# Reordering mixing, routing and top-k pieces between the row gathers of a hybrid attention and expert layer

**Profile.** One profiled execution on the slowest core, in us unless ns is written; L12 is line 12 of the kernel. 1 busy time (PEld: TensorE's weight loads), 2 busy tenths in 40 slices (PEclk: granted clock), 3 DMA queues, 4 the chain that ended last, 5 costly groups with the idle time before them and its releaser, 6 DMA issues. The chain is left out here.

```text
span 3487.3 us, 36754 instructions
## 1 busy us (share of the span) xinstructions
PE 2092.9 (60%) x11089; PEld 1160.8 (33%) x11089; DVE 2148.2 (62%) x6671; ACT 360.4 (10%) x649; POOL 2085.5 (60%) x2078
## 2 busy tenths in 40 slices
PE   6899967746746666565756475646664333433365
PEld 4665744624524533242414142414241000100011
DVE  3343477774687788568856885688567664554400
ACT  2232120110011010001000110011000000000000
POOL 1000045557654677677766776777677777777765
PEclk9999978868767767786878687868785665565578
DMA  8614279979977899999999999999999999999998
GB/s 275 181 47 130 66 250 337 312 274 344 385 256 262 344 364 408 403 409 385 405 405 407 377 403 407 404 382 409 409 409 387 404 401 409 396 409 409 409 395 337
DMA packets 418957, 1203.40 MB, mean 345 GB/s; under 512 B 63345, under 2 KB 139970, under 8 KB 416834
## 3 DMA queue, kind: packets, MB, share of 16 engines
q0 software_dynamic: 294912, 1073.87, 79.0%
q1 hardware_dynamic: 41842, 83.00, 6.5%
q10 hardware_dynamic: 82000, 44.08, 4.6%
HBM read 1179.80 MB, written 21.00 MB: 344 GB/s over the span
## 5 line engine op out<-in xcount | busy, mean ns | idle before, releaser
L1023 POOL DMA_INDIRECT U<-in_expert_u,eidx x1024 | 1051.2, 1027 | 493.1 <-issue 277.8
L2131 DVE CUSTOM_DVE_ANT_0 U<-U,h1c 128x512 f32<-128x512 f32 x1368 | 875.2, 690 | 559.7 <-DMA U<-in_expert_u,eidx 526.8
L1380 PE MATMUL bank<-V,ZH 128*32 128x512 f32 x3200 | 592.4, 878 | 729.0 <-DMA V<-in_expert_v,eidxT 708.0
L1032 POOL DMA_INDIRECT V<-in_expert_v,eidxT x704 | 709.3, 1007 | 296.4 <-issue 199.7
L1380 PEld LDWEIGHTS bank<-V,ZH 128*32 128x32 f32 x3200 | 119.3, 139 | 1081.1 <-issue 1079.0
L2120 DVE CUSTOM_DVE_ANT_0 U<-U,h1c 128x1024 f32<-128x1024 f32 x256 | 304.2, 1225 | 81.7 <-DMA U<-in_expert_u,eidx 64.9
L317 PE MATMUL bank<-V,U 128*128 128x387 f32 (+2 forms) x896 | 266.5, 456 | 12.7 <-PEq L315 12.6
L1054 POOL COPY eidx<-eidx_n 128x128 uint32<-128x128 uint32 x8 | 3.2, 397 | 408.1 <-POOLq L1053 408.1
L1380 PE MATMUL bank<-arena,ZH 128*32 128x512 f32 x512 | 114.2, 1041 | 219.0 <-DMA arena<-in_expert_v,eidxT 219.0
L1197 PE MATMUL bank<-arena,wq 128*128 128x128 f32 x1856 | 233.2, 282 | 9.9 <-PEq L1192 8.6
L1197 PEld LDWEIGHTS bank<-arena,wq 128*128 128x128 f32 x1856 | 222.6, 197 | 26.4 <-issue 26.1
(11 more groups left out here) (305 smaller groups left out, 2834.0 us busy)
## 6 DMA issues: line engine op xcount, KB each, us to landing
arena<-in_w_out SPq DMA_DIRECT2D x56, 512.0 KB, 7.5
U<-in_w_in ACTq DMA_DIRECT2D x36, 512.0 KB, 3.9
U<-in_expert_u,eidx POOLq DMA_INDIRECT x1024, 9.4
V<-in_expert_v,eidxT POOLq DMA_INDIRECT x800
raw<-proj_dram SPq DMA_DIRECT2D x8, 1344.0 KB, 36.4
wq<-in_w_query SPq DMA_DIRECT2D x4, 2048.0 KB, 15.5
proj_dram<-U ACTq DMA_DIRECT2D x33, 192.0 KB, 1.9
arena<-in_w_query SPq DMA_DIRECT2D x6, 1024.0 KB, 8.7
```

Source lines behind the costliest of these rows:

```text
L1023: pool.indirect_dma_start(U[:, c % NU, :], None, expert_u[0], rows(ap=eidx[:, e, c:c + 1], axis=0)).then_inc(g_u[c % NU], 16)
L1032: pool.indirect_dma_start(v_rows[r][:, c % 4, :], None, expert_v[0], rows(ap=eidxT[:, e, token:token + 1], axis=0)).then_inc(g_v[2 * r + c ...
L1380: last = nc.tensor.matmul(acc_ps[NSTEP * j:NSTEP * j + NSTEP, 512 * n:512 * n + 512], Zb[:, at - i:at - i + NSTEP], buf[j][:, 512 * n:512 ...
L2131: ins = nc.vector.tensor_tensor_reduce(out=U[:, c % NU, lo:lo + D // 2], in0=U[:, c % NU, lo:lo + D // 2], in1=rows[:, lo:lo + D // 2], sc ...
```

**Old kernel.**

| what | value |
|---|---|
| time, median of 3 runs | 3495.71 us (3489.96 to 3500.26) |
| time of the profiled execution | 3489.38 us |
| its span | 3487.3 us |
| TensorE matmul busy | 2092.9 us (60%) |
| VectorE busy | 2148.2 us (62%) |
| GpSimd busy | 2085.5 us (60%) |
| ScalarE busy | 360.4 us (10%) |
| bytes moved by DMA | 1203.40 MB, mean 345 GB/s |
| packets' share of the gather queue | 79.0% of 16 engines' span |
| mean granted TensorE clock | 0.753 of full |

**Computes.**

```python
def reference(x, ...):                      # 1024 tokens of 1024 features, float32
    h = layer_norm(x, ln_in_g, ln_in_b)
    mix = mixing_sublayer(h, ...)           # window attention + gated delta rule + output projection
    h = layer_norm(2 ** 0.25 * h + mix, ln1_g, ln1_b)
    ffn = peer_sublayer(h, w_query, sub_keys, expert_u, expert_v)
    return layer_norm(2 ** 0.25 * h + ffn, ln2_g, ln2_b)

def peer_sublayer(h, w_query, sub_keys, expert_u, expert_v):
    q = (h @ w_query).reshape(S, 8, 2, 128)
    scores = einsum('shpd,hpnd->shpn', q, sub_keys)         # 8 heads x 2 x 128 keys
    s_top, i_top = top_k(scores, 16)
    cand = (s_top[..., 0, :, None] + s_top[..., 1, None, :]).reshape(S, 8, 256)
    best, ci = top_k(cand, 16)                              # 128 experts for each token
    expert, gates = looked_up(i_top, ci), softmax(best)
    act = gelu(einsum('tkd,td->tk', expert_u[expert], h)) * gates
    return einsum('tk,tkd->td', act, expert_v[expert])
```

**Patch.** The tables are rewritten. In the U stretch of tile 0 pieces 37 to 39 of tile 1 leave halves 61 to 63 for 64 and 65, behind the last dot product. In the V stretch mixing pieces of tile 2 come ahead of the look-ups of the same half, 13 instead of 9 of them, and TensorE's part of pieces 48 and 49 goes from halves 76 and 77 to 86 and 88. In the mixed stretch mixing of tile 3 begins at half 25 instead of 31 and its piece 22 is at 61 instead of 55; pieces 37 to 49 of tile 2 end at 54 instead of 61. In the looped segments the routing (23 to 30) and pieces 31 to 36 go from the end of a segment to halves 8 to 24 of the following one. The transposed lists get another PSUM place, the seventh gathered tile's V rows use four buffers only from step 12 on, and the clearing of the Z buffer moves ahead of the last four dot products.

```diff
+WIDER_RING = [i % 2 if i < 12 else i % 4 for i in range(NSTEP)]
...
 VECTOR_AT = [0, 2, 4, 6, 9, 11, 13, 15, 17, 19, 21, 23, 25, 26, 28, 30, 32, 33, 35, 36, 38, 40, 42] + list(range(43, 51)) + [
-    54, 55, 56, 57, 58, 59, 61, 62, 63, 65, 66, 67, 69, 70, 71, 72, 73, 74, 75]
-TENSOR_AT = VECTOR_AT[0:31] + [51] + VECTOR_AT[32:35] + [60] + VECTOR_AT[36:48] + [76, 77]
+    54, 55, 56, 57, 58, 59, 64, 64, 65, 66, 68, 69, 70, 72, 73, 74, 75, 76, 79]
+TENSOR_AT = VECTOR_AT[0:31] + [51] + VECTOR_AT[32:35] + [60] + VECTOR_AT[36:48] + [86, 88]
...
-EARLY_MIX = phase(range(9), [60, 66, 70, 72, 76, 80, 84, 88, 92])
-EARLY_MIX_PE = phase(range(9), [64, 64, 72, 74, 78, 82, 86, 90, 94])
-EARLY_MIX_ACT = phase(range(9), [64, 66, 72, 74, 78, 82, 86, 90, 94])
-LATE_MIX = phase(list(range(9, 23)) + list(range(31, 37)),
-                 [1, 2, 4, 5, 7, 8, 9, 10, 12, 12, 13, 14, 15, 17, 25, 26, 27, 28, 29, 30])
-LATE_MIX_PE = tensor_phase(LATE_MIX, **route_phase(18, 2), n35=31)
-NEXT_MIX = phase(list(range(23)) + list(range(31, 37)),
-                 [31, 33, 34, 35, 36, 37, 38, 39, 40, 41, 42, 43, 44, 45, 46, 47, 48, 49, 49, 51, 53, 54, 55,
-                  62, 63, 63, 63, 63, 63])
-NEXT_MIX_PE = tensor_phase(NEXT_MIX, **route_phase(57, 2))
-FIRST_TAIL = phase(range(37, 50), [33, 34, 38, 40, 42, 44, 46, 48, 50, 52, 54, 60, 61])
-FIRST_TAIL_PE = {48: 60, 49: 62}
-MIX = phase(list(range(23)) + list(range(31, 37)),
-            [7, 9, 11, 13, 15, 17, 19, 21, 23, 25, 27, 29, 31, 33, 35, 36, 37, 39, 39, 41, 43, 45, 47,
-             55, 57, 59, 60, 62, 63])
-MIX_PE = tensor_phase(MIX, **route_phase(49, 1))
-TAIL = phase(range(37, 50), [1, 3, 10, 14, 18, 20, 22, 26, 28, 30, 32, 50, 52])
-TAIL_PE = {48: 51, 49: 54}
+EARLY_MIX = phase(range(13), [60, 66, 68, 68, 72, 74, 76, 78, 80, 82, 84, 86, 88])
+EARLY_MIX_PE = phase(range(13), [64, 64, 74, 76, 78, 80, 82, 84, 86, 88, 90, 92, 94])
+LATE_MIX = phase(list(range(13, 23)) + list(range(31, 37)),
+                 [1, 2, 3, 4, 6, 6, 7, 8, 10, 12, 18, 19, 20, 21, 22, 24])
+LATE_MIX_PE = tensor_phase(LATE_MIX, **route_phase(13, 2), n35=25)
+NEXT_MIX = phase(range(23), [25, 26, 28, 30, 31, 33, 34, 36, 38, 39, 41, 43, 44, 46, 47, 49, 50, 52, 52, 55, 57, 59, 61])
+NEXT_MIX_PE = tensor_phase(NEXT_MIX)
+FIRST_TAIL = phase(range(37, 50), [27, 29, 32, 35, 37, 39, 42, 44, 46, 48, 50, 51, 54])
+FIRST_TAIL_PE = {48: 53, 49: 55}
+MIX = phase(range(23), [23, 25, 27, 29, 31, 33, 35, 36, 38, 39, 41, 42, 44, 45, 47, 48, 50, 51, 51, 54, 57, 59, 61])
+MIX_PE = tensor_phase(MIX)
+TAIL = phase(range(31, 50), [14, 16, 18, 19, 21, 22, 24, 26, 28, 30, 32, 34, 36, 38, 40, 42, 44, 46, 54])
+TAIL_PE = tensor_phase({}, **route_phase(8, 1), n35=24, n48=53, n49=55)
+TAIL_ACT = {26: TAIL_PE[26], 30: TAIL_PE[30], 39: TAIL[39]}
...
 def ring_of(t, i):
-    return LAST_RING[i] if isinstance(t, int) and t >= T - 3 else MIXED_RING[i]
+    if isinstance(t, int) and t >= T - 3:
+        return WIDER_RING[i] if t == T - 3 else LAST_RING[i]
+    return MIXED_RING[i]
...
+        def ids_ps(t):
+            return banks[0][:, 2 * P:3 * P] if isinstance(t, int) and t == 0 else g[3][:, 0:P]
...
-                        if n == 23:
+                        if n == 23 and isinstance(t, int) and t < 3:
                             pe.wait_ge(b_h1T, 1)
...
                 def segment(t, ahead):
+                    if ahead > 0:
+                        pe.wait_ge(b_h1T, 1)
+                        pe.sem_inc(b_h1T, -1)
                     seed()
...
                         if s == 0:
-                            if ahead > 0:
-                                piece(35, t + 1)
                             norm_rows(2, t_ln)
...
                 for s in range(USEG):
+                    if s == USEG - 1:
+                        dve.wait_ge(k_stored, 16)
+                        nc.vector.memset(Zb, 0.0).then_inc(g_zero, 1)
                     dot(0, 4 * s)
...
-                dve.wait_ge(k_stored, 16)
-                nc.vector.memset(Zb, 0.0).then_inc(g_zero, 1)
                 scale_gates()
+                at(VECTOR_AT, 2 * USEG, 1)
                 seeded()
                 next_rows(h1n[:, :], b_h1n_free)
-                for half in range(2 * USEG, 2 * (USEG + VSEG)):
+                for half in range(2 * USEG + 1, 2 * (USEG + VSEG)):
+                    at(EARLY_MIX, half, 2)
                     at(VECTOR_AT, half, 1)
-                    at(EARLY_MIX, half, 2)
```

More of the change, by code:

```diff
@@ L56 @@
 VECTOR_AT = [0, 2, 4, 6, 9, 11, 13, 15, 17, 19, 21, 23, 25, 26, 28, 30, 32, 33, 35, 36, 38, 40, 42] + list(range(43, 51)) + [
-    54, 55, 56, 57, 58, 59, 61, 62, 63, 65, 66, 67, 69, 70, 71, 72, 73, 74, 75]
-TENSOR_AT = VECTOR_AT[0:31] + [51] + VECTOR_AT[32:35] + [60] + VECTOR_AT[36:48] + [76, 77]
+    54, 55, 56, 57, 58, 59, 64, 64, 65, 66, 68, 69, 70, 72, 73, 74, 75, 76, 79]
+TENSOR_AT = VECTOR_AT[0:31] + [51] + VECTOR_AT[32:35] + [60] + VECTOR_AT[36:48] + [86, 88]
 SCALAR_AT = [1, 2, 5, 6, 9, 11, 13, 15, 17, 19, 21, 23, 25, 26, 28, 31, 32, 33, 35, 36, 38, 40, 42] + VECTOR_AT[23:39] + [
-    64] + VECTOR_AT[40:]
+    65] + VECTOR_AT[40:]
 def phase(numbers, halves):
@@ L939, in v_arrived @@
             if isinstance(t, int) and t >= T - 3:
-                return 32 * (first_fills[r] + (T - 4) * tile_fills[r] + (t - (T - 3)) * LAST_RING.count(r)
-                             + LAST_RING[:i + 1].count(r))
+                past = WIDER_RING.count(r) if t > T - 3 else 0
+                ring = LAST_RING if t > T - 3 else WIDER_RING
+                return 32 * (first_fills[r] + (T - 4) * tile_fills[r] + past + ring[:i + 1].count(r))
             return (t * tile_fills[r] + (first_fills[r] - tile_fills[r] + MIXED_RING[:i + 1].count(r))) * 32
@@ L947, in wide_arrived @@
                 r = i % 4
-                return 32 * ((first_fills[r] + (T - 4) * tile_fills[r] + 2 * LAST_RING.count(r)) * (t > 0) + i // 4 + 1)
+                return 32 * ((first_fills[r] + (T - 4) * tile_fills[r] + WIDER_RING.count(r) + LAST_RING.count(r)) * (t > 0) + i // 4 + 1)
             return 16 * ((132 if t > 0 else 16) + c // 16) + 16
@@ L1088, in _ @@
                         mixed(e, MIXED_RING)
-                for e in range(2):
-                    mixed(e, LAST_RING)
+                mixed(0, WIDER_RING)
+                mixed(1, LAST_RING)
                 for c in range(P):
@@ L1344, in piece @@
                         pe.sem_inc(b_fex, -1)
-                        nc.tensor.transpose(b0[:, 2 * P:3 * P], flat(lists_for(t).fex), ident).then_inc(b_fexT, 1)
+                        nc.tensor.transpose(ids_ps(t), flat(lists_for(t).fex), ident).then_inc(b_fexT, 1)
                     elif n == 49:
@@ L1645, in segment @@
                             if ahead > 0:
-                                at(TAIL, half, t + 1)
+                                at(TAIL_ACT, half, t + 1)
                             if ahead > 1:
@@ L1675, in _ @@
                         at(SCALAR_AT, half, 1)
-                        at(EARLY_MIX_ACT, half, 2)
+                        at(EARLY_MIX_PE, half, 2)
                     if s - 1 in LATE_SLOTS:
@@ L2008, in piece @@
                             dve.sem_inc(b_scores, -1)
+                        if n == 33 and isinstance(t, int) and t == T - 1:
+                            for r in range(2, NRING):
+                                dve.sem_inc(g_vfree[r], 1)
                         half = (n - 31) // 2
@@ L2111, in piece @@
                         dve.sem_inc(b_fexT, -1)
-                        nc.vector.tensor_copy(eidxT_n[:, :], b0[:, 2 * P:3 * P]).then_inc(s_dve, 1)
+                        nc.vector.tensor_copy(eidxT_n[:, :], ids_ps(t)).then_inc(s_dve, 1)
                         dve.wait_ge(s_dve, 1)
@@ L2256, in _ @@
                     segment(t + 2, 2)
-                for r in range(2, NRING):
-                    dve.sem_inc(g_vfree[r], 1)
                 segment(T - 2, 1)
```

**After the run.** The edit cost 0.66% of the run time.

The changed kernel takes 3518.99 us (median of 10 runs, 3510.35 to 3522.97) beside 3494.51 us for the kernel before on the same chip (10 runs, 3486.61 to 3507.14). The ratio is 1.0066, 95% interval 1.0052 to 1.0080: slower by about 24 us. The profiled execution took 3504.85 us (span 3502.8 us); it is shorter than any of the ten, so stage times from it add up to 15.5 us more than before rather than 24.

A forecast was written before the change was run, and what follows sets the result against it. Expert rows moved by DMA at 397 GB/s were taken to bound the kernel from 1300 us on, with gains only before it. 35 + 10 + 5 + 5 = 55 us, from 3496 to 3441 us, range 3395 to 3492.

The forecast's parts named there:

- The steady segments keep the same work, so I count 5 us: Looped segments, from 1300 us on: work unchanged and gather-bound whatever the order; 5 us gained from a less crowded boundary.
- The way to the other side: Four looped segments: denser mixing beside the top-k tail makes VectorE's stands stop gathers, 20 us each; about 3520 us; slower 0.15.
- wider spacing of the levels: First mixed stretch: 23 mixing pieces over 36 halves instead of 24 cover VectorE's stands, regaining 35 of 51 us.
- earlier lists and the emptier end: Mixed stretch's end: lists at half 54 remove GpSimd's 11.1 us wait, five routing pieces leave half 63; 10 us gained.
- the old hole: First mixed stretch, 1000 to 1100 us before the change: 205 and 181 GB/s, about 51 us said to be lost.
- dot products that free rows earlier: V stretch, 600 to 800 us: dot products ahead of three top-k pieces release rows earlier, perhaps 12 us gained.
- mixing in TensorE's in-order stream: V stretch: four more mixing pieces on TensorE's queue, with stands, take back most of the 12 us, leaving 5 net.

**Why the prediction was wrong.**

**The main cause.** The change makes the kernel slower (3519 us against 3495) because over a long part of each of the four looped segments VectorE gets more work than fits beside the gathers. A segment has 64 half-steps ("halves"); each brings four gathers of 0.524 MB, 5.1 us at full rate, and the dot products with two of them, 2.5 us of VectorE. Routing and the first top-k now open the segment, and mixing begins at half 23 instead of 7; its longest pieces and the levels of its triangular inverse then fall among the look-ups of the expert numbers, while halves 0 to 13 hold none of VectorE's pieces. From half 22 to the middle of half 44 VectorE worked for 133.8 us without waiting for a row, 5.9 us a half; before, its fullest part was halves 0 to 29 at 5.0 us. From 2080 to 2185 us it was busy for 87 of 105 us, waited 0.8 us for gathered rows, and the transfers ran at 337 GB/s instead of 404. The four segments grew from 1434.9 to 1480.3 us. With the look-ups alone moved on to halves 44 to 53 the kernel took 3477.7 us, 41 us less than the changed one and 0.55% less than before; with the look-ups done a second time at their places of the change it took 3525.6 us again.

**"The steady segments keep the same work, so I count 5 us" of gain: the step that failed.** The sum over a segment is the same, but the price lies in the halves. The prediction took the steady segments as bound by the gathers, whatever the order of the other work; the new order made VectorE the limit of a part of them. A sum by halves would have shown it: 2.5 us for the dot products, 2.9 us for a look-up, 2.6 to 6.6 us for a mixing piece from 4 to 9, against 5.1 us of gathers. Measured: 45 us of loss instead of 5 us of gain.

**The way to the other side.** The prediction named mixing, packed closer beside the top-k tail, as what could turn the change into a loss, and put it at 20 us in each looped segment; it was 11 on average. The place was right and the kind of cost was not: it spoke of stands, in which VectorE waits for TensorE and ScalarE. With the look-ups moved away VectorE stood longer at the levels of that part (8.8 us against 3.1) and the kernel was still 41 us faster. Too much work was the main cost; whether the stands make the 13 us that the segments still lost with the look-ups moved was not tried. That its 3520 us came within 1 us of the measured time was luck: 80 us of loss less 55 of gain, where 45 and about 27 were measured in the stages concerned. Its chance, 0.15 with the rest of "slower", was far too low: it needed no bad luck, only a sum by halves.

**The mixed stretch.** The prediction counted 35 us for the wider spacing of the levels and 10 us for the earlier lists and the emptier end, 45 in all; from its first gather of U rows to the next tile's lists the stretch gained 37 us. The mechanism held: VectorE's stands at the levels around the old hole, 4.71 and 4.25 us, fell to 1.75 us or less, and the wait for the lists (11.1 us) is gone. The first term was mis-sized. With the new segments put alone into the kernel before, so that routing and the first top-k leave the end of the stretch, it gained 13 us, which leaves about 24 of the 35 for the new halves. There the wait for the lists fell to 1.0 us without their piece moving: the crowded end had caused that wait, not the half of the lists. The window around the old hole still has 257 and 338 GB/s, because the pieces that no longer wait are work all the same: from 950 to 1060 us VectorE was busy for 94 of 110 us and never waited for a row.

**The V stretch.** Predicted: 12 us from dot products that free rows earlier, most of it lost again to mixing in TensorE's in-order stream, 5 us net. Both were there and larger. By the 49th gather of V rows the changed kernel was 21 us ahead (322.7 us after the first list, 344.2 before). Then TensorE's weighted sums came late behind mixing, and GpSimd stood 18.4 us, until 829.6 us, for a U buffer that still held a row to be summed (6.3 us before). By the first gather of tile 1's U rows it was 10 us behind. Three kernels with the new early tables took 381 to 385 us from the first list to that gather, two with the old ones 371 and 380: a small loss is likely, the gain of 5 us is not there.

**The average and the stretch.** VectorE is busy for 61% of the span and for 83% (87.42 of 105 us) of the window where it sets the pace. The Trainium skill, "Perfetto Trace Analysis", section Identifying the Most-Contended Engine, takes occupancy as a fair measure for VectorE of how close it is to its roofline. The trace is at odds with that: 83% was where VectorE set the pace, while from 2009 to 2061 us it was busy for 90% and the transfers still ran at 409 GB/s. The same page of the Trainium skill, section Optimization Strategy, says that kernels can have several regimes with a different most-contended engine in each. The trace agrees: in the third looped segment VectorE waited for rows up to half 22 and again from half 44 on, and for none in between.

**What to carry to other kernels.**

When work is only moved in a kernel bound by transfers, sum each engine's work by step of the loop, not by loop, and compare it with the transfers of those steps. A single overfull step is not the test: before, one half held 10.05 us of VectorE's work (2009.71 to 2019.76 us) and 400 GB/s flowed around it, because the 30 halves from the segment's start came to 5.0 us each. The test is a run of steps: 22.5 halves at 5.9 us against 5.1 us of gathers cost 11 us a segment. An early stage runs once and a looped segment four times here: about 27 us won once were outweighed by 11 us lost in each of four.

**What was not expected of the hardware.**

The busy share did not show where VectorE set the pace. In the window where it did (2080 to 2185 us) its instructions were busy for 87.4 of 105 us, 83%, and the transfers fell to 337 GB/s; just before, it was busy for 46.61 of 52 us, 90%, and they ran at 409:

```profile
2009.00:2061.00 52.00, 21.27 (x109) 7.31 (x109) 46.61 (x206) 7.78 (x18) 39.05 (x40) 0.60 1.03 409
```

A likely reason, argued and not tested, is that the eight U buffers, four halves of rows, let VectorE fall behind for a while before gathers have to stop. In the later window the nine longest groups of its waits come to 11.2 us, none of them over 2.3 us at a time; waiting for gathered rows was 0.8 us of them. Small steps that wait for each other on the same engine (0.24 and 0.37 us in the timeline of a level and the dot products behind it) leave less to give away than the busy share says.

With one core running, the DMA engines held 409 to 410 GB/s over many windows of 50 us in which gathers of 4 KB rows were nearly all that moved. The Trainium skill, "DMA: Bandwidth & Descriptors", section Bandwidth, has 425 GB/s for a 16 MB transfer. The trace stays 4% under that.
